# Four channel groups of one block per step of the state-space scan, in a decoder layer on eight cores

## The chip, the cores and the metric

The kernel runs one decoder layer on the 8 cores of one Trainium2 chip. Each core computes 64 of the 512 tokens of the output, from inputs of its own and a weight stream that is the same on every core; the cores do not exchange anything. The metric is the device time of the slowest core in microseconds. Three runs of the kernel before took 831.88, 830.27 and 881.88 us; their median, 831.88 us, is the time before.

## The reference, cut to what matters

The layer has a token-mixing block (sparse attention beside a state-space branch, gated and merged), cross-attention into 256 memory tokens, and a gated feed-forward block. The change touches the state-space branch alone:

```python
# u: (512 tokens, 512 channels) seen as 32 groups of 16 channels; 64 complex states per group
bu_re = einsum('bsgc,gpc->bsgp', ug, bbar_re)      # the drives
bu_im = einsum('bsgc,gpc->bsgp', ug, bbar_im)
x[t]  = a * x[t-1] + bu[t]                         # complex, diagonal, over all tokens
y     = einsum('bsgp,gcp->bsgc', xr, c_re) - einsum('bsgp,gcp->bsgc', xi, c_im) + d_skip * ug
g     = gelu(y);  y_b = g * sigmoid(g @ w_glu + b_glu)
```

The 2048 states are 16 tiles of 128 states (two groups of 16 channels, so 32 channels, each). Four such tiles belong to one block of 128 channels.

## The kernel before, in words

**The stages.** All weights come in one stream of pieces ("units", mostly 1 MB) that SyncE's queue loads in a fixed order into a ring of 7 slots and some areas that become free later. TensorE works through them in the same order: `s` (the state-space input), then `keys` and `q` units in turn, `values` and `ga` in turn, `gb`, two memory units `m`, then `wa` with an `m` after every second unit, `glu`, `wb`, `wo`, the cross-attention, `up` and `down`. A load waits for TensorE to have finished the unit that lay in its slot, and the loads behind it on the queue wait too.

**The state-space steps.** The scan over the last 128 tokens is done in four steps q = 0 to 3, each with 4 of the 16 state tiles. A step consists of: powers of the poles (GpSimd, transposed by TensorE in `s5_turn`), the sum over the tokens before (`s5_past`), the drives (`s5_drive`, TensorE: 8 matmuls with 32 contracted rows and 128 x 128 results), their copy to SBUF by ScalarE (`s5_drive` of ScalarE), then on VectorE `unturn`, `scan` and `turn_back`, the outputs (`s5_out`, TensorE: 8 matmuls with 32 x 66 results) and `keep_y` on VectorE. The four tiles of step q are those that hold channels 32q to 32q+31 of each of the four blocks of 128 channels.

**What sets the order.** Nothing is scheduled at run time: each engine has its list of instructions in written order. On TensorE, tables (`q_jobs`, `ga_jobs`, `gb_jobs`) say after which unit such a step is issued. VectorE's order in the stage that matters here is also written out: `shift(5)`, `unturn(2)`, `normalise(3)`, `split_memory(0)`, `normalise(4)`, `split_memory(1)`, `scan(2)`, `normalise(5)`, `turn_back(2)`, `keep_y(2)`, `memory(1)`, `split_memory(2)`, `unturn(3)`, `split_memory(3)`, `scan(3)`, ... A memory unit on TensorE multiplies high and low parts of its weights; `split_memory(k)` makes the low part of unit k on VectorE (after ScalarE made the high part), so memory unit k cannot start before it. ScalarE's order there is `split_memory(2)`, `s5_drive(3)`, `split_memory(3)`.

**The side banks.** The results of all such side jobs go to two PSUM banks in turn; `fill` takes the next one and waits until its last content was read, `ended` reports it as full, `filled` waits for that, `read` gives it back. From the first memory unit on, one of the two is left for side jobs.

In the trace's names `s_in` is the state-space input of the last 128 tokens, `s_area` the area of all state-space tables, states and drives (so `bank<-s_in,s_area` is a drive and `bank<-s_area` an output `y`), `window` the normalised input of the 66 tokens of this core, `acc` the attention result that `wa` multiplies, `relu`, `score` and `mem_norm` scratch of the memory's norm. L386 is the one line of all matmuls, L423 the transposes, L896, L899 and L902 VectorE's multiply, subtract and add, L931 `split_low`, L1106 the scan, L1485 ScalarE's copy, L849 the loads of the stream.

Of the kernel before, what the change touches and what calls it, by code (L numbers as in the profile page):

```python
# [31 lines left out]
P = 128  # L32
# [10 lines left out]
SB = SSM // P  # L43
GROUPS, GC, GP = 32, 16, 64
# [128 lines left out]
def layer(nc, wstream, xt, memt, params, xrows, gfinal, b_re, b_im, c_re, c_im, rel, onehot, strips, out):  # L173
    ctx = ExitStack()
    with ctx:
# [187 lines left out]
        def _(pe):  # L363
# [100 lines left out]
            def s5_past(q):  # L464
                def job():
                    pe.wait_ge(sem("s_kept"), QT)
                    for n in range(2):
                        copied(pe, f"powers{q}{n}")
                        b = fill(f"past{q}{n}")
                        for j in range(SB):  # L470
                            at = j * P + q * 2 * GC
# [5 lines left out]
            def s5_drive(q):  # L477
                def job():
                    copied(pe, "s_in")
# [9 lines left out]
            def s5_drive_half(q, n):  # L489

                r = slice(2 * GC * q, 2 * GC * (q + 1))
                b = fill(f"drive{q}{n}")
                for j in range(SB):
                    ins = mm(b[:, j * P:(j + 1) * P], bbt[r, n, j, :], s_in[r, j, :], True, True)
                ended(ins, f"drive{q}{n}")

            def s5_out(q):
                def job():
                    pe.wait_ge(sem("states_ready"), q + 1)
                    b = fill(f"y{q}")  # L500
                    r = slice(2 * GC * q, 2 * GC * (q + 1))
                    for j in range(SB):
                        for n in range(2):
                            ins = mm(b[r, j * WIN:(j + 1) * WIN], cc[:, n, j * SB + q, :], xs[:, n, j, :], n == 0, n == 1)
# [151 lines left out]
            q_jobs = {0: [turn_s], 1: [turn_b], 3: [s5_turn(0)], 4: [s5_past(0)], 5: [s5_drive(0)], 6: [s5_turn(1)], 10: [s5_past(1)],  # L656
# [8 lines left out]
            def ga_ready(j):  # L665
                if j == 0:
                    pe.wait_ge(sem("keys_kept"), 1 + KVH)
                else:
# [3 lines left out]
                       6: [s5_drive(1)], 7: [s5_turn(3)], 12: [s5_past(3)]}  # L672
# [10 lines left out]
            def gb_ready(j):  # L683
                if j == 0:
                    pe.wait_ge(sem("q_kept2"), QUERY_MOVES[2])
                else:
# [4 lines left out]
                       9: [logits(4)], 10: [turn_prob(3), weigh(2)], 11: [s5_out(1), s5_drive(2)], 12: [logits(5)],  # L691
                       13: [turn_prob(4), weigh(3)], 14: [turn_prob(5)], 15: [weigh(4)]}
# [1408 lines left out]
```

## Time and profile before

| | |
|---|---|
| runs | 831.88, 830.27, 881.88 us (median 831.88) |
| profiled execution: span of the slowest core, the time that the sums here are made against | 832.2 us |
| spans of the eight cores | 824.0 to 832.2 us |
| TensorE busy | 751.3 us, 90% |
| VectorE, GpSimd, ScalarE busy | 290.2, 205.8, 142.1 us |
| DMA moved | 257.21 MB, mean 309 GB/s |

The page gives the profiled execution's time as its span, 832.2 us, 0.3 us over the median of the three runs. Busy TensorE time includes matmuls that overlap, and a share of 90% over the span does not say which stretch is bound by what. A row of the timeline reads: start, busy us, engine, line, operation, tiles, shapes, count, and in brackets the idle time before it and what ended it. Each fp32 matmul appears as two records, so x16 is 8 matmuls. "issue" in such a bracket is a wait for something that the profile does not name. Rows of windows give, per engine, busy us and the number of instructions, then the granted TensorE clock as a share of 2.4 GHz, the busy share of the DMA engines and GB/s.

### The profile page before, as it was taken

To read this page: it belongs to the slowest core of one execution; us is meant where nothing else is said; L and a number is where in the kernel's file an instruction comes from. 1 tells how busy PE (TensorE), PEld (TensorE's weight loads), DVE (VectorE), ACT (ScalarE), POOL (GpSimd) and SP (SyncE) were. 2 spreads that over 40 slices of the span, in tenths; PEclk is the share of its full clock that TensorE was granted. 3 is DMA by queue.
4 is the path that set the end of the run, shared out by engine and by line. 5 is a ranking of instruction groups with operands and counts; after the bars stand their busy time and mean duration, and the time that the engine had idled before them with its cause. 6 is when DMAs were issued, how large, how long until landed. Compare 5 with 4: busy or idle time off the path is not lost.

```text
span 832.2 us, 19816 instructions; the slowest of 8 cores (824.0 to 832.2 us)
## 1 busy us (share of the span) xinstructions
PE 751.3 (90%) x9052; PEld 413.7 (50%) x9052; DVE 290.2 (35%) x484; ACT 142.1 (17%) x250; POOL 205.8 (25%) x300
## 2 busy tenths in 40 slices
PE   5999999999798889999958999999999999976654
PEld 4877888688677789544533222222222225311111
DVE  6963336676456756511312003012040404200001
ACT  7922211320142314220111001000000000000001
POOL 0987988953205000000000003003030303200000
PEclk9999999999799999999968888888899999999999
DMA  8948878769999798999999998999999999999994
GB/s 263 328 153 235 277 250 275 245 225 328 328 340 307 262 323 300 332 339 341 341 338 336 344 344 305 330 335 330 339 333 342 340 340 337 342 336 346 337 337 182
DMA packets 42116, 257.21 MB, mean 309 GB/s; under 512 B 4816, under 2 KB 4816, under 8 KB 14256
## 3 DMA queue, kind: packets, MB, share of 16 engines
q1 hardware_dynamic: 39888, 250.84, 88.7%
q10 hardware_dynamic: 2144, 5.10, 2.4%
q8 instruction: 71, 1.16, 0.5%
q14 instruction: 13, 0.11, 0.0%
HBM read 254.61 MB, written 1.18 MB: 307 GB/s over the span
## 4 chain that ended last, share of the span: by engine, by line
PE 49%; DMA 12%; DVE 2%; issue 2%; ACT 1%; DVEq 0%; ACTq 0%
PE bank L386 49%; DMA late<-wstream 4%; DMA x_area<-wstream 4%; DMA s_area<-wstream 4%; PE bank L423 1%; DVE s_area L896 0%; DVE ring_parts L931 0%; DVE score L1172 0%; DVE x_area_parts L1180 0%; DVE late L896 0%; DVE s_rows L902 0%; ACT L1482 0%; DVE queries L1416 0%; DVE late L1472 0%; ACT queries L1713 0%
## 5 line engine op out<-in xcount | busy, mean ns | idle before, releaser
L1772 POOL TENSOR_TENSOR relu<-queries,par 128x1024 f32<-128x1024 f32 (+1 forms) x6 | 16.2, 2703 | 406.0 <-DVE queries L906 406.0
L386 PE MATMUL bank<-ring,acc 128*32 128x512 f32 (+1 forms) x960 | 109.0, 598 | 0.0
L1772 POOL TENSOR_TENSOR s_area<-s_area 128x512 f32<-128x512 f32 (+9 forms) x106 | 94.8, 895 | 34.1 <-ACT s_area L1485 26.3
L386 PE MATMUL bank<-window,ring 128*64 128x66 f32 x2816 | 93.4, 226 | 8.1 <-issue 8.1
L386 PEld LDWEIGHTS bank<-window,ring 128*64 128x64 f32 x2816 | 87.7, 140 | 22.4 <-issue 21.3
L386 PE MATMUL bank<-x_area_parts,ring_parts 128*128 128x256 f32 (+1 forms) x352 | 81.9, 344 | 3.4 <-DVE ring_parts L931 2.9
L386 PE MATMUL bank<-s_area,acc 128*32 128x512 f32 (+1 forms) x648 | 75.8, 620 | 0.0
L386 PE MATMUL bank<-ring_parts,x_area_parts 128*128 128x512 f32 x224 | 66.4, 402 | 9.7 <-DVE late_parts L991 9.7
L931 DVE TENSOR_TENSOR ring_parts<-ring,ring_parts 128x1024 fp32r<-128x1024 f32 (+2 forms) x40 | 44.5, 1119 | 69.4 <-ACT ring_parts L1485 69.1
L386 PEld LDWEIGHTS bank<-ring,acc 128*32 128x32 f32 x960 | 31.9, 117 | 70.7 <-issue 66.3
L1437 DVE TENSOR_SCALAR late<-bank,small 128x512 f32<-128x512 f32 (+1 forms) x6 | 4.2, 706 | 175.2 <-PE bank L386 175.2
L386 PEld LDWEIGHTS bank<-x_area_parts,ring_parts 128*128 128x128 f32 x352 | 54.6, 193 | 19.5 <-issue 8.1
L386 PEld LDWEIGHTS bank<-ring_parts,x_area_parts 128*128 128x128 f32 x224 | 42.1, 194 | 18.2 <-issue 9.9
L1485 ACT ACTIVATE ring_parts<-ring 128x1024 fp32r<-128x1024 f32 (+2 forms) x40 | 36.0, 912 | 83.5 <-DMA ring<-wstream 83.5
L386 PEld LDWEIGHTS bank<-s_area,acc 128*32 128x32 f32 x648 | 21.9, 118 | 51.6 <-issue 49.0
L902 DVE TENSOR_TENSOR s_rows<-s_rows,bank 128x512 f32<-128x512 f32 x8 | 5.5, 685 | 119.4 <-PE bank L386 119.3
L386 PE MATMUL bank<-ring,x_area 128*32 128x512 f32 x272 | 32.4, 596 | 14.7 <-DMA ring<-wstream 14.7
L1485 ACT ACTIVATE late<-bank,small 128x512 f32<-128x512 f32 (+1 forms) x12 | 7.8, 652 | 181.2 <-PE bank L386 181.2
L386 PE MATMUL bank<-s_area,x_area 128*32 128x512 f32 x224 | 26.4, 596 | 8.3 <-DMA s_area<-wstream 8.3
L386 PE MATMUL bank<-late,acc 128*32 128x512 f32 (+1 forms) x312 | 33.5, 568 | 0.3 <-DVE acc L896 0.3
L386 PE MATMUL bank<-x_area,acc 128*32 128x512 f32 x264 | 33.5, 660 | 0.0
L386 PE MATMUL bank<-late_parts,ring_parts 128*128 128x512 f32 x80 | 31.6, 394 | 0.0
(264 smaller groups left out, 871.3 us busy)
## 6 DMA issues: line engine op xcount, KB each, us to landing
ring<-wstream SPq DMA_DIRECT2D x110, 1024.0 KB, 10.3
s_area<-wstream SPq DMA_DIRECT2D x49, 1024.0 KB, 19.4
late<-wstream SPq DMA_DIRECT2D x24, 1024.0 KB, 13.3
x_area<-wstream SPq DMA_DIRECT2D x23, 1024.0 KB, 12.5
ring<-wstream SPq DMA_DIRECT2D x24, 512.0 KB, 10.8
keys_area<-wstream SPq DMA_DIRECT2D x11, 1024.0 KB, 10.6
late<-xt SPq DMA_DIRECT2D x16, 256.0 KB, 15.1
ring<-wstream SPq DMA_DIRECT2D x8, 336.0 KB, 9.3
```

The lines of the kernel that those rows point to most:

```text
L386: return nc.tensor.matmul(out_, lhs, rhs, start=start, stop=stop)
L423: ins = nc.tensor.transpose(b[:, i * P:(i + 1) * P], src[:, i * P:(i + 1) * P], ident)
L902: return nc.vector.tensor_tensor(out_, a, b, ALU.add)
L931: nc.vector.tensor_tensor(low(u, n), slots[SLOT[u]][:, 0:n], high(u, n).bitcast(F32), ALU.subtract).then_inc(sem("w_lo"), 1)
L1437: nc.vector.tensor_scalar(rows[:, 1, 0:w], banks[1][:, 0:w], small[:, 93:94], None, ALU.mult).then_inc(sem("up_rows1"), 1)
L1485: return nc.scalar.activation(out_, in_, ACT.Copy, scale=scale)
L1772: return nc.gpsimd.tensor_tensor(out_, a, b, op)
```

## The change

The four state tiles of step q are now those of one block of 128 channels (channels 128q to 128q+127) instead of a quarter of each block. All index expressions follow (`q::SB` becomes `q * SB:(q + 1) * SB`).

- Outputs: the four tiles write four different groups of 32 output partitions, one 66-wide column range, instead of one group of partitions and four column ranges; `keep_y` adds 128 x 66 elements instead of 32 x 264.
- Drives: the four tiles read four different groups of 32 contracted rows. Each bank now takes the real and imaginary drives of two tiles. The matmuls of one step are issued in two halves h = 0 and 1, after two successive units; in a half, tiles h and h + 2 write to the two banks alternately. The first matmul of the second half waits on a semaphore that the first half raised.
- The last step's drives, for which one side bank is left, come in four parts of two matmuls after the `wa` units 0 to 3 instead of two parts of four after unit 0 and after unit 1 with its memory unit.
- Around these, the turn of the powers and, in the `gb` stage, some attention steps move by one unit; ScalarE's copies of the drives and of two of the powers move accordingly.

```diff
-            def s5_drive(q):
+            def s5_drive(q, h):
                 def job():
...
-                    for n in range(2):
-                        copied(pe, ("b_re", "b_im")[n])
-                        b = fill(f"drive{q}{n}")
-                        for j in range(SB):
-                            ins = mm(b[:, j * P:(j + 1) * P], bbt[r, n, j, :], s_in[r, j, :], True, True)
-                        ended(ins, f"drive{q}{n}")
+                    if h == 0:
...
+                        for i in range(2):
+                            open_banks[q, i] = fill(f"drive{q}{i}")
+                    else:
+                        pe.wait_ge(sem("drive_half"), DRIVES[q])
+                    for n in range(2):
+                        for i in range(2):
+                            j = 2 * i + h
+                            r = slice(2 * GC * j, 2 * GC * (j + 1))
+                            at = (2 * h + n) * P
+                            ins = mm(open_banks[q, i][:, at:at + P], bbt[r, n, q, :], s_in[r, q, :], True, True)
+                            if h == 1 and n == 1:
+                                ended(ins, f"drive{q}{i}")
+                    if h == 0:
+                        ins.then_inc(sem("drive_half"), 1)
...
+            def last_drive(i, h):
+
+                if h == 0:
+                    open_banks[3, i] = fill(f"drive3{i}")
+                else:
+                    pe.wait_ge(sem("drive_half"), 4 + i)
+                j = 2 * i + h
+                r = slice(2 * GC * j, 2 * GC * (j + 1))
+                for n in range(2):
+                    at = (2 * h + n) * P
+                    ins = mm(open_banks[3, i][:, at:at + P], bbt[r, n, 3, :], s_in[r, 3, :], True, True)
...
             def s5_out(q):
...
-                    r = slice(2 * GC * q, 2 * GC * (q + 1))
-                    for j in range(SB):
-                        for n in range(2):
-                            ins = mm(b[r, j * WIN:(j + 1) * WIN], cc[:, n, j * SB + q, :], xs[:, n, j, :], n == 0, n == 1)
+                    for n in range(2):
+                        for j in range(SB):
+                            r = slice(2 * GC * j, 2 * GC * (j + 1))
+                            ins = mm(b[r, 0:WIN], cc[:, n, q * SB + j, :], xs[:, n, j, :], n == 0, n == 1)
...
             for k in range(HEADS):
                 feature_unit("wa", k, lambda i: ya[:, i, :], wa_bank, wa_ready)
+                if k < 4:
+                    last_drive(k // 2, k % 2)
                 if k % 2 == 1:
                     memory_unit(M_FIRST + k // 2)
-                if k in (0, 1):
-                    s5_drive_half(3, k)
...
-                read(plus(y[r, :, :], b[r, 0:SB * WIN].rearrange("p (j t) -> p j t", j=SB), y_in[r, :, :]), f"y{q}")
+                read(plus(y[:, q, :], b[:, 0:WIN], y_in[:, q, :]), f"y{q}")
...
-                    read(copy(bu[:, n, :, :], b[:, :].rearrange("p (j t) -> p j t", j=SB)), f"drive{q}{n}")
+                    read(copy(bu[:, :, 2 * n:2 * n + 2, :], b[:, :].rearrange("p (h n t) -> p n h t", h=2, n=2)), f"drive{q}{n}")
```

In the tables, `s5_drive(0)` after `q` unit 5 becomes (0, 0) after 5 and (0, 1) after 6; `s5_drive(1)` after `ga` unit 6 becomes halves after 6 and 7; `s5_drive(2)` after `gb` unit 11 becomes halves after 11 and 12, and `logits(5)` moves from unit 12 to 13, `turn_prob(4)` with `weigh(3)` from 13 to 14, `turn_prob(5)` from 14 to 15.

TensorE, from the output of step 2 to memory unit 3 (`acc` rows are the `wa` units, the pair `x_area_parts,ring_parts` and `ring_parts,x_area_parts` one memory unit). Before:

```order
L386 MATMUL bank<-s_area 32x66 x8
L386 MATMUL bank<-acc,ring 64x66 x32
L386 MATMUL bank<-s_in,s_area 128x128 x4
L386 MATMUL bank<-acc,ring 64x66 x32
L386 MATMUL bank<-x_area_parts,ring_parts 128x256 x12
L386 MATMUL bank<-ring_parts,x_area_parts 128x512 x6
L386 MATMUL bank<-s_in,s_area 128x128 x4
L386 MATMUL bank<-acc,ring 64x66 x32
L386 MATMUL bank<-acc,x_area 64x66 x32
L386 MATMUL bank<-x_area_parts,ring_parts 128x256 x12
```

The same place of the changed kernel:

```order
L386 MATMUL bank<-s_area 32x66 x8
L386 MATMUL bank<-acc,ring 64x66 x32
L386 MATMUL bank<-s_in,s_area 128x128 x2
L386 MATMUL bank<-acc,ring 64x66 x32
L386 MATMUL bank<-s_in,s_area 128x128 x2
L386 MATMUL bank<-x_area_parts,ring_parts 128x256 x12
L386 MATMUL bank<-ring_parts,x_area_parts 128x512 x6
L386 MATMUL bank<-acc,ring 64x66 x32
L386 MATMUL bank<-s_in,s_area 128x128 x2
L386 MATMUL bank<-acc,x_area 64x66 x32
L386 MATMUL bank<-s_in,s_area 128x128 x2
L386 MATMUL bank<-x_area_parts,ring_parts 128x256 x12
```

The last drives stood ahead of the two `wa` units 2 and 3; they now end behind both, directly ahead of memory unit 3.

TensorE, the `gb` stage around step 2 (`window` rows are `gb` units, `keys_area,queries` 128x512 `logits`, 128x128 `weigh`). Before, from unit 11 on:

```order
L386 MATMUL bank<-window,ring 64x66 x32
L386 MATMUL bank<-s_area 32x66 x8
L386 MATMUL bank<-s_in,s_area 128x128 x8
L386 MATMUL bank<-window,ring 64x66 x32
L386 MATMUL bank<-keys_area,queries 128x512
L386 MATMUL bank<-window,ring 64x66 x32
L423 MATMUL bank<-par,late 128x128 x4
```

The same place of the changed kernel:

```order
L386 MATMUL bank<-window,ring 64x66 x32
L386 MATMUL bank<-s_area 32x66 x8
L386 MATMUL bank<-s_in,s_area 128x128 x4
L386 MATMUL bank<-window,ring 64x66 x32
L386 MATMUL bank<-s_in,s_area 128x128 x4
L386 MATMUL bank<-window,ring 64x66 x32
L386 MATMUL bank<-keys_area,queries 128x512
L386 MATMUL bank<-window,x_area 64x66 x32
L423 MATMUL bank<-par,late 128x128 x4
```

`logits(5)`, with which VectorE's `shift(5)` starts, stood behind unit 12 and stands behind unit 13.

## Rows read from the trace of the kernel before

**Rows 1.** Spans and granted clock of the cores, the slowest one.

```profile
core 4: 832.2 us, clock 0.944
```

**Rows 2.** Windows of core 4: us, busy of PE, PEld, DVE, ACT, POOL, clock, DMA share, GB/s.

```profile
188.00:264.00 76.00, 69.03 (x1362) 57.50 (x1360) 42.23 (x94) 16.41 (x31) 22.11 (x46) 0.93 0.99 334
320.00:324.00 4.00, 4.00 (x38) 4.00 (x37) 3.18 (x6) 0.34 (x2) 0.00 (x0) 1.00 0.43 133
324.00:504.00 180.00, 164.46 (x1774) 79.01 (x1776) 37.91 (x69) 25.60 (x47) 0.00 (x0) 0.89 1.00 340
504.00:604.00 100.00, 100.00 (x768) 27.21 (x764) 17.44 (x16) 5.29 (x7) 16.10 (x6) 0.81 0.93 325
```

**Rows 3.** The chain that ended last, in order of time: start us, us, what.

```profile
456.99 264.02 PE bank L386 x2391
721.01 33.48 DMA x_area<-wstream
```

**Rows 4.** Page part 5, the group of the `q`, `ga` and `gb` units.

```profile
L386 PE MATMUL bank<-window,ring 128*64 128x66 f32 x2816 | 93.4, 226 | 8.1 <-issue 8.1
```

**Rows 5.** Timeline of PE around the drives of step 1: start us, us, what.

```profile
172.98 2.09 PE L386 MATMUL bank<-window,ring 128*64 128x66 f32 x64
174.99 2.05 PE L386 MATMUL bank<-s_in,s_area 32*128 32x128 f32 x16
176.97 2.09 PE L386 MATMUL bank<-window,ring 128*64 128x66 f32 x64
```

**Rows 6.** Timeline of PE: eight matmuls on eight tiles, and one full one.

```profile
151.57 1.09 PE L386 MATMUL bank<-kit,queries 64*32 64x512 f32 x16
...
229.58 1.12 PE L386 MATMUL bank<-keys_area,queries 128*128 128x512 f32 x2 [0.33 <-ACT keys_area L1485]
```

**Rows 7.** Timeline of PE from the end of `gb` to memory unit 3.

```profile
263.12 1.12 PE L386 MATMUL bank<-keys_area,queries 128*128 128x512 f32 x2
...
267.75 0.22 PE L386 MATMUL bank<-window,ring 128*64 128x66 f32 x1 [1.49 <-issue]
...
283.56 1.11 PE L386 MATMUL bank<-s_area 128*32 128x66 f32 x16 [1.92 <-DVE s_area L1121]
284.59 2.09 PE L386 MATMUL bank<-acc,ring 128*64 128x66 f32 x64
...
290.54 1.64 PE L386 MATMUL bank<-x_area_parts,ring_parts 128*128 128x256 f32 x12 [0.76 <-DVE ring_parts L931]
...
293.48 1.15 PE L386 MATMUL bank<-s_in,s_area 32*128 32x128 f32 x8
...
300.67 2.93 PE L386 MATMUL bank<-x_area_parts,ring_parts 128*128 128x256 f32 x12 [2.15 <-DVE ring_parts L931]
```

**Rows 8.** Timeline of DVE in the same stretch.

```profile
264.29 0.69 DVE L1254 CUSTOM_DVE_ANT_0 late<-bank,late 128x512 f32<-128x512 f32 x1 [4.57 <-PE bank L386]
...
271.78 0.15 DVE L1262 RECIPROCAL small<-small 128x1 f32<-128x1 f32 x1
275.27 0.35 DVE L1265 TENSOR_SCALAR head_out<-bank,small 128x128 f32<-128x128 f32 x1 [3.33 <-PE bank L386]
...
284.76 0.43 DVE L902 TENSOR_TENSOR y<-bank,y_in 32x264 f32<-32x264 f32 x1 [1.26 <-issue]
...
295.40 2.62 DVE L896 TENSOR_TENSOR s_area<-s_area 128x512 f32<-128x512 f32 x4 [4.92 <-ACT s_area L1485]
...
299.39 1.22 DVE L931 TENSOR_TENSOR ring_parts<-ring,ring_parts 128x1024 fp32r<-128x1024 f32 x1
```

**Rows 9.** Timeline of ACT: the copy of the last drives.

```profile
294.67 0.60 ACT L1485 ACTIVATE s_area<-bank 128x512 f32<-128x512 f32 x1 [6.28 <-PE bank L386]
```

**Rows 10.** Timeline of PE behind a long wait, and the clock then.

```profile
217.43 1.59 PE L386 MATMUL bank<-window,ring 128*64 128x66 f32 x23 [4.85 <-issue]
...
220.96 3.79 PE L386 MATMUL bank<-window,ring 128*64 128x66 f32 x64
```

**Rows 11.** Window as in Rows 2, behind the wait of 4.85 us.

```profile
216.00:220.00 4.00, 2.57 (x27) 1.90 (x27) 0.00 (x0) 0.00 (x0) 0.00 (x0) 0.50 0.98 370
```

More of the change, by code:

```diff
@@ L489, in s5_drive_half @@
-            def s5_drive_half(q, n):
-                r = slice(2 * GC * q, 2 * GC * (q + 1))
-                b = fill(f"drive{q}{n}")
-                for j in range(SB):
-                    ins = mm(b[:, j * P:(j + 1) * P], bbt[r, n, j, :], s_in[r, j, :], True, True)
-                ended(ins, f"drive{q}{n}")
+                    if h == 0:
+                        copied(pe, "s_in")
+                        copied(pe, "b_re")
+                        copied(pe, "b_im")
+                        for i in range(2):
+                            open_banks[q, i] = fill(f"drive{q}{i}")
+                    else:
+                        pe.wait_ge(sem("drive_half"), DRIVES[q])
@@ new lines, in s5_drive @@
+                return job
+            def last_drive(i, h):
[8 more added lines that the diff above has]
+                    ins = mm(open_banks[3, i][:, at:at + P], bbt[r, n, 3, :], s_in[r, 3, :], True, True)
+                if h == 1:
+                    ended(ins, f"drive3{i}")
+                else:
+                    ins.then_inc(sem("drive_half"), 1)
@@ L690, in _ @@
                        5: [turn_prob(0), logits(2)], 6: [turn_prob(1), weigh(0)], 7: [logits(3)], 8: [turn_prob(2), weigh(1)],
-                       9: [logits(4)], 10: [turn_prob(3), weigh(2)], 11: [s5_out(1), s5_drive(2)], 12: [logits(5)],
-                       13: [turn_prob(4), weigh(3)], 14: [turn_prob(5)], 15: [weigh(4)]}
+                       9: [logits(4)], 10: [turn_prob(3), weigh(2)], 11: [s5_out(1), s5_drive(2, 0)], 12: [s5_drive(2, 1)],
+                       13: [logits(5)], 14: [turn_prob(4), weigh(3)], 15: [turn_prob(5), weigh(4)]}
             for k in range(KD):
@@ L1819, in coarse @@
                 def coarse(r):
-                    return hi[:, 2 * r, q::SB, ::-1].unsqueeze(3).to_broadcast(shape)
+                    return hi[:, 2 * r, q * SB:(q + 1) * SB, ::-1].unsqueeze(3).to_broadcast(shape)
                 def fine(r):
-                    return lo[:, 2 * r, q::SB, ::-1].unsqueeze(2).to_broadcast(shape)
+                    return lo[:, 2 * r, q * SB:(q + 1) * SB, ::-1].unsqueeze(2).to_broadcast(shape)
                 re, im = (pw[:, n, :, :].rearrange("p j (h l) -> p j h l", l=LO) for n in range(2))
@@ L1847, in of @@
                 def of(a):
-                    return a[:, :].rearrange("p (j c) -> p j c", c=2 * GC)[:, q::SB, :].unsqueeze(2).to_broadcast(shape)
+                    return a[:, :].rearrange("p (j c) -> p j c", c=2 * GC)[:, q * SB:(q + 1) * SB, :].unsqueeze(2).to_broadcast(shape)
                 vr, vi = vsum[:, 0, :, :, :], vsum[:, 1, :, :, :]
@@ L1911, in coarse @@
                 def coarse(r):
-                    return hi[:, 2 * r + 1, q::SB, :].unsqueeze(3).to_broadcast(shape)
+                    return hi[:, 2 * r + 1, q * SB:(q + 1) * SB, :].unsqueeze(3).to_broadcast(shape)
                 def fine(r):
-                    return lo[:, 2 * r + 1, q::SB, :].unsqueeze(2).to_broadcast(shape)
+                    return lo[:, 2 * r + 1, q * SB:(q + 1) * SB, :].unsqueeze(2).to_broadcast(shape)
                 table = pw if q == 2 else cs
```

26 lines of the change are left out of this document (12 added, 14 removed).

## The prediction

> **What bounds the kernel now.** I read the cores first, then the windows, then the chain of waits, and at last the timelines of the places that the change touches. The slowest core has a span of 832.2 us at a mean clock of 0.944 [rows 1]. The windows show four stages with different limits [rows 2]: from 188 to 264 us the DMA engines are busy 0.99 of the time and TensorE is not (69.03 of 76 us); in a window at 320 the DMA share is only 0.43 while TensorE is full; from 324 to 504 the DMA share is 1.00; from 504 to 604 TensorE is full, at a clock of 0.81, and DMA stands at 0.93. The chain then goes through TensorE to 721 us and through the stream of weights after that [rows 3]. What a saved microsecond is worth follows from this. Ahead of 188 us a faster TensorE frees ring slots earlier and the whole stream moves forward with it. Between 188 and 264 us a saving only makes TensorE wait longer: the wait of 1.49 us at 267.75 is for something unnamed, which in a stretch of full DMA I read as a unit's load [rows 7]. From there to about 324 us TensorE and VectorE set the pace again, and what happens by then is carried by the saturated stream, unchanged, to the end. So I sum shifts at three points: 188, 284 and 324 us. The stages behind are taken as they are: nothing in them is edited.
>
> **Outputs, one step.** Before, the 8 matmuls of an output step hold TensorE from 283.56 to 284.59, 1.03 us, or 0.13 us each [rows 7]. They all write the same group of 32 partitions, so they follow one another. Now four write four groups. What that gives is seen in the dots: eight matmuls of 512 columns on eight tiles are busy 1.09 us, the same as one full matmul of 512 columns, 1.12 us [rows 6]. So I count two rounds of 0.13 us, 0.26 us, and a saving of 0.77 us per step; nothing saved and the whole 1.03 us are the ends.
>
> **Drives, steps 0 to 2.** Before, 8 matmuls take from 174.99 to 176.97, 1.98 us, 0.25 us each, all on one row group [rows 5]. Now pairs stand on two row groups and two banks, so a half of four takes two rounds, 0.5 us. Each half needs one more entry into another tile shape. Its cost is not seen in the rows: the unit ahead of the drives gives way after 2.01 us, less than its busy 2.09 us [rows 5]. Bounds are 0 and the time of one running matmul, 0.23 us [rows 4]; I take 0.1 us, nearer to the row that shows nothing. A step costs 2 x 0.6 = 1.2 us and saves 0.78 us; with no overlap at all it would cost 0.1 to 0.2 us more than before. The Trainium skill (TensorEngine Tiling (Array Packing), Key Properties) speaks against splitting: changing the tile mode drains TensorE. By it, an entry and an exit of 0.23 us for each of the four extra halves that count, less the 0.4 us in my sum, would make it 1.4 us slower than I forecast; the row above shows no such drain.
>
> **Ahead of 188 us** lie the output of step 0 and the drives of steps 0 and 1: 0.77 + 2 x 0.78 = **-2.3 us**. The halves end the drives one unit later, but VectorE takes them up far behind both, after other splits. The output of step 1 and the drives of step 2 lie inside the saturated stretch and count for nothing.
>
> **Between 264 and 284 us.** The output of step 2 waits 1.92 us for VectorE (`turn_back(2)`) [rows 7]. VectorE's chain began with `shift(5)` at 264.29, right behind `logits(5)`, which ended at 264.24 [rows 7, 8]. Without its wait of 3.33 us for TensorE it needs 264.24 to 271.78, then a reciprocal of 0.15 us, then 275.27 to 283.56 [rows 7, 8]: 7.54 + 0.15 + 8.29 = 16.0 us. Now `logits(5)` follows the unit whose load ended the wait at 267.75. That unit ends at 267.97, `logits(5)` takes 1.06 us more (1.12 busy, less the overlap), and the output of step 2 could start at 269.03 + 16.0 = 285.0 instead of 283.56: **+1.5 us**. The steps of TensorE that moved one unit back all end before VectorE asks for them, by about 0.1 us at the tightest, `weigh(4)`. If the 3.33 us wait stayed as well, +4.8 us would be the upper end; -1.9 us (the wait gone) the lower.
>
> **From the output of step 2 to memory unit 2.** TensorE waits 0.76 us for VectorE's split, 290.54 [rows 7]. VectorE's part starts with the addition at 284.76, of 264 columns and 0.43 us [rows 8]. It starts 0.77 us earlier relative to the output's start, and with 66 columns on all partitions I give it 0.2 us less (between 0 and 0.43). TensorE has 0.2 us less than before of work there (two parts of 0.6 us instead of one of 1.15 us plus nothing), and still arrives first. **-1.0 us**.
>
> **From memory unit 2 to memory unit 3**, the step that decides. Before: the second half of the last drives follows memory unit 2 at 293.48; ScalarE copies it at 294.67, VectorE starts `unturn(3)` at 295.40 and `split_memory(3)` at 299.39, and TensorE, having done `wa` units 2 and 3 meanwhile, waits 2.15 us and starts memory unit 3 at 300.67 [rows 7 to 9]. From the end of the drives (294.63) that is 6.04 us. On VectorE and ScalarE the order is unchanged, so the split of unit 3 still stands behind `unturn(3)`, and that behind the last drive. But the last drive is now issued behind `wa` unit 3, directly ahead of memory unit 3. The two units no longer cover the 6.04 us: TensorE stands still for all of it. Between the two memory units' starts there will be 2.94 us of unit 2, two `wa` units of 2.01 us [rows 5], two parts of two drives on one row group each, 0.6 us, and 6.04 us: 14.2 us instead of 10.13 us: **+4.1 us**. The bounds are the extra parts alone, +0.1 us, and 4.5 us with the drains.
>
> **The clock.** Behind the wait of 4.85 us at 217.43 the granted clock is 0.50, i.e. 1.2 GHz [rows 10, 11], and a unit takes 3.79 us instead of 2.09 us, after 23 records at 1.59 us instead of 0.75 us: 2.5 us lost. Behind 2.15 us memory unit 3 already shows 2.93 us where unit 2 shows 1.64 us: 1.3 us lost [rows 7]. A wait of 6 us I put at the first price: **+1.3 us** more (0 to 2.5 us). Then the output of step 3 saves its 0.77 us ahead of `glu`: **-0.8 us**.
>
> **Sum:** -2.3 + 1.5 - 1.0 + 4.1 + 1.3 - 0.8 = **+2.8 us**, against the profiled 832.2 us: 835.0 us. The median of the runs is 0.3 us below the profile, so I say 834.7 us. ScalarE's copies keep their 512 columns each and I cost their new order of reading at nothing: its own waits ahead of them are 6.28 us at the last one [rows 9]; if it took longer there it would add one for one.
>
> **The rivals.** (A) *The savings arrive and the moved work costs nothing*, because the loads are the limit at 284 to 324 us too, so that TensorE's stall falls where it would wait anyway. For it: the DMA engines are full from 324 us on; against it: the share of 0.43 at 320 us, where the queue waits for TensorE [rows 2]. It gives 832.2 - 2.3 - 1.0 - 0.8 = 828.1 us. (B) *The row groups don't overlap* for drives of 32 rows and 128 columns, whose time may be that of loading weights. The dots of rows 6 have narrow tiles and can't exclude it. Each of drives 0 and 1 then loses 0.78 us of saving and up to 0.2 us: 836.9 us. (C) *The clock stays down*, which ends on the other side. The 6 us stall before memory unit 3 drops TensorE to 1.2 GHz; its work up to `glu`, some 22 us of short matmuls with pauses, runs at half clock throughout instead of the first 5 us, and adds up to 20 us: about 854 us. It decides over 2% from about 14 us of further low clock. Against it: the clock is back at 1.00 soon behind both waits, as the unit times of rows 7 and 10 tell on either side. (D) *The change doesn't do what it says*: the halves run back to back with the neighbours but nothing overlaps, outputs either; then +2.8 + 1.9 + 2.3 = 839.2 us.
>
> **How the numbers follow.** I give my forecast 0.60 (831.5 to 838.5), A 0.19, B 0.11, C 0.04, D 0.03, and 0.03 for anything else. The range from 827 to 841 takes in A, B and D and the single bounds of the `shift(5)` chain and of the clock (their upper ends together, +4.5 us, give 839.5 us), and leaves out C. 2% is 16.6 us, about what a measurement of this kernel can tell from no change. All cases but C are within it: faster by over 2% 0.01, within 0.94, slower 0.05.
>
> **What will show it.** Drives of steps 0 to 2: each half about 0.5 us between the starts of its neighbours; more than 0.9 us speaks for B. Outputs: about 0.3 us; 1.0 us speaks for D. The output of step 2 starts about 16 us behind the end of `logits(5)`, with TensorE waiting 1 to 2 us. Ahead of memory unit 3 TensorE waits about 6 us for L931 instead of 2.15 us, and the clock falls to 0.50 behind it. TensorE ahead of 188 us is 2.3 us earlier at the same unit; the end of `glu` is 2 to 3 us later, and the end with it. If the 6 us wait is there but the end of the kernel has not moved, the step "what happens by 324 us is carried to the end" is wrong. If the wait is not there, my reading of the written order is.

## The result and the profile after

The changed kernel takes 839.02 us (median of 8 runs, 836.22 to 842.42), the kernel before 832.88 us beside it (median of 8 runs). The ratio is 1.0073, with a 95% interval of 1.0048 to 1.0097: slower by 0.7%, well below 2%. Executions in which one die ran disturbed, longer at a lower clock, are left out of this ratio and of all those below.

Cores and die of the profiled execution (span, granted clock), to be laid beside [rows 1]:

```profile
core 4: 836.8 us, clock 0.944
die 0 (median of its cores): 831.3 us, clock 0.974
die 1 (median of its cores): 835.2 us, clock 0.945
```

Its slowest core is the same core 4 at the same mean clock, 4.6 us longer. The mean of the eight spans went from 828.25 to 833.0 us. Shifts of single cores scatter widely (at `glu` from 2.1 us earlier to 7.8 us later), so core 4 is used below for how a place looks, and the mean of the eight cores for how much it shifts.

Windows of core 4, with the columns of [rows 2]:

```profile
188.00:264.00 76.00, 68.82 (x1431) 57.06 (x1430) 44.25 (x98) 16.33 (x31) 27.61 (x50) 0.96 0.99 332
320.00:324.00 4.00, 4.00 (x36) 3.92 (x34) 3.52 (x7) 0.00 (x0) 0.00 (x0) 1.00 0.80 260
324.00:504.00 180.00, 163.21 (x1738) 78.56 (x1740) 37.81 (x69) 25.92 (x48) 0.00 (x0) 0.88 0.97 330
504.00:604.00 100.00, 100.00 (x800) 27.58 (x796) 17.45 (x16) 5.29 (x7) 16.09 (x6) 0.85 0.94 324
```

The stages have the same limits as before; on core 4 the DMA share from 324 to 504 us is now 0.97, not 1.00. TensorE's busy time fell from 751.3 to 747.1 us, and the kernel became slower all the same: the loss is waiting.

Timeline of TensorE of core 4, output of step 2 to memory unit 3, which answers to [rows 7]:

```profile
280.59 0.44 PE L386 MATMUL bank<-s_area 128*32 128x66 f32 x16 [1.99 <-DVE s_area L1143]
280.96 2.09 PE L386 MATMUL bank<-acc,ring 128*64 128x66 f32 x64
282.98 0.71 PE L386 MATMUL bank<-s_in,s_area 32*128 32x128 f32 x4
283.62 2.09 PE L386 MATMUL bank<-acc,ring 128*64 128x66 f32 x64
...
286.63 1.68 PE L386 MATMUL bank<-x_area_parts,ring_parts 128*128 128x256 f32 x12 [0.29 <-DVE ring_parts L953]
...
292.29 2.09 PE L386 MATMUL bank<-acc,x_area 128*64 128x66 f32 x64
294.30 0.71 PE L386 MATMUL bank<-s_in,s_area 32*128 32x128 f32 x4
301.04 2.93 PE L386 MATMUL bank<-x_area_parts,ring_parts 128*128 128x256 f32 x12 [6.03 <-DVE ring_parts L953]
```

The last row holds the main reading: TensorE stands for 6.03 us, where it stood for 2.15 us before, and what ends the wait is VectorE's split of the weights (L953, L931 before). The wait is 6.03 or 6.04 us on all eight cores, and memory unit 3 takes 2.93 us behind it, as at [rows 7] of before, instead of 1.64 us. Before, only four cores (0, 1, 4, 7) showed 2.79 to 2.93 us there, and four showed 1.64 to 1.66 us.

What VectorE (first fence) and ScalarE (second fence) did in that time, beside [rows 8, 9]:

```profile
281.15 0.23 DVE L924 TENSOR_TENSOR y<-bank,y_in 128x66 f32<-128x66 f32 x1 [0.62 <-issue]
...
295.77 2.62 DVE L918 TENSOR_TENSOR s_area<-s_area 128x512 f32<-128x512 f32 x4 [9.20 <-ACT s_area L1506]
...
299.76 1.22 DVE L953 TENSOR_TENSOR ring_parts<-ring,ring_parts 128x1024 fp32r<-128x1024 f32 x1
```

```profile
295.05 0.60 ACT L1506 ACTIVATE s_area<-bank 128x512 f32<-128x512 f32 x1 [8.07 <-PE bank L386]
295.54 2.94 ACT L1506 ACTIVATE ring_parts<-ring 128x1024 fp32r<-128x1024 f32 x3
```

In order: the last drive at 294.30, ScalarE's copy at 295.05, `unturn(3)` at 295.77, the split at 299.76, the memory unit at 301.04. VectorE waits 9.20 us for the copy. The split behind it needs nothing of the drives, and nor does ScalarE's high part of the same weights, which stands behind the copy (295.54).

The loads stood still for a part of that time too. Window of core 4, with the columns of [rows 2], first before, then after:

```profile
300.00:320.00 20.00, 19.33 (x328) 17.71 (x328) 13.54 (x27) 3.92 (x7) 0.00 (x0) 0.91 0.94 326
```

```profile
300.00:320.00 20.00, 18.96 (x325) 17.00 (x326) 13.26 (x26) 3.93 (x7) 0.00 (x0) 0.84 0.65 226
```

The DMA share falls from 0.94 to 0.65; over the eight cores it is 0.82 to 0.97 before and 0.61 to 0.77 after.

Timeline of TensorE around the two halves of the drives of step 2, to be laid beside [rows 5]:

```profile
253.79 0.44 PE L386 MATMUL bank<-s_area 128*32 128x66 f32 x16
254.73 0.71 PE L386 MATMUL bank<-s_in,s_area 32*128 32x128 f32 x8 [0.50 <-DVE y L924]
255.37 0.51 PE L386 MATMUL bank<-window,ring 128*64 128x66 f32 x9
...
258.01 0.71 PE L386 MATMUL bank<-s_in,s_area 32*128 32x128 f32 x8
258.65 2.09 PE L386 MATMUL bank<-window,ring 128*64 128x66 f32 x64
```

A half of four matmuls takes 0.64 us between the starts of its neighbours (258.01 to 258.65), an output step 0.37 us (280.59 to 280.96) instead of 1.03 us. The 0.50 us in the second row was not foreseen by the prediction: the first half opens both side banks at once, and one of them still holds the output of step 1, which VectorE has not read yet. It lies in the stretch of full DMA (0.99 from 188 to 264 us).

### The profile page after: what moved, and what is told of

Same layout as the page of the kernel before. It is cut to its first block, busy times and chain, and to the rows that moved or that the text cites. A ratio compares the mean times of both kernels' runs of the same rounds, so it can differ in the third digit from the quotient of the medians.

```text
span 836.8 us, 19816 instructions; the slowest of 8 cores (827.5 to 836.8 us)
## 1 busy us (share of the span) xinstructions
PE 747.1 (89%) x9052; PEld 408.5 (49%) x9052; DVE 291.4 (35%) x484; ACT 141.6 (17%) x250; POOL 206.0 (25%) x300
## 3 DMA queue, kind: packets, MB, share of 16 engines
q8 instruction: 71, 1.16, 0.6%
## 4 chain that ended last, share of the span: by engine, by line
PE 50%; DMA 12%; DVE 2%; issue 2%; ACT 0%; DVEq 0%; ACTq 0%; SPq 0%
PE bank L386 50%; DMA late<-wstream 4%; DMA x_area<-wstream 4%; DMA s_area<-wstream 4%; PE bank L423 1%; DVE s_area L918 0%; DVE ring_parts L953 0%; DVE score L1193 0%; DVE x_area_parts L1201 0%; DVE late L918 0%; DVE s_rows L924 0%; ACT L1503 0%; DVE queries L1437 0%; DVE late L1493 0%; ACT queries L1734 0%
## 5 line engine op out<-in xcount | busy, mean ns | idle before, releaser
L386 PE MATMUL bank<-ring,acc 128*32 128x512 f32 (+1 forms) x960 | 107.1, 590 | 0.0
L1793 POOL TENSOR_TENSOR s_area<-s_area 128x512 f32<-128x512 f32 (+9 forms) x106 | 98.6, 930 | 32.6 <-ACT s_area L1506 24.8
L386 PE MATMUL bank<-s_area,acc 128*32 128x512 f32 (+1 forms) x648 | 73.3, 602 | 0.0
L953 DVE TENSOR_TENSOR ring_parts<-ring,ring_parts 128x1024 fp32r<-128x1024 f32 (+2 forms) x40 | 45.1, 1137 | 63.5 <-ACT ring_parts L1506 63.2
```

Source lines behind the costliest of these rows:

```text
L386: return nc.tensor.matmul(out_, lhs, rhs, start=start, stop=stop)
L953: nc.vector.tensor_tensor(low(u, n), slots[SLOT[u]][:, 0:n], high(u, n).bitcast(F32), ALU.subtract).then_inc(sem("w_lo"), 1)
L1793: return nc.gpsimd.tensor_tensor(out_, a, b, op)
```

## The experiments

To place a shift, I read when the same instruction starts on each of the eight cores and take the mean. "Glu" is the first matmul of `glu`, at 318.68 us before and 321.91 us after.

### The last drives put back (two runs, on the same chip at different times)

```diff
-                if k < 4:
-                    last_drive(k // 2, k % 2)
+                if k < 2:
+                    last_drive(0, k)
                 if k % 2 == 1:
                     memory_unit(M_FIRST + k // 2)
+                if k == 1:
+                    last_drive(1, 0)
+                    last_drive(1, 1)
```

> The changed kernel, but the last step's second bank of drives (parts (1,0) and (1,1)) is issued directly behind memory unit 2, as before, instead of behind the wa units 2 and 3. Theory 1 (the loss comes from the 6.04 us chain from the last drive to memory unit 3, which lost its cover of two wa units): TensorE waits about 2.1 us instead of 6.03 us ahead of memory unit 3, the clock is back sooner, glu starts about 4.5 us earlier in its profile (near 317.5 us as a mean of the eight cores, where the changed kernel has 321.9), and the median falls by as much, to about 834 to 835 us. Theory 2 (what is lost ahead of glu is hidden by the saturated loads, and the kernel is slower for something behind glu, such as the clock in the cross-attention): glu starts earlier, but the time stays within 1.5 us of 839 us.

Measured: 1.0021 (0.9966 to 1.0076). The same kernel again, for a narrower interval:

> The changed kernel with the last step's drives as before (one half after wa unit 0, the other directly behind the first memory unit of that stage), once more, for a narrower interval. If the place of the last drives is the whole loss, the ratio to the kernel before is 0.998 to 1.002 and VectorE's chain ahead of memory unit 3 leaves TensorE 1.5 to 2.5 us of waiting, glu starting 1 to 2 us earlier than in the kernel before. If the loss comes from elsewhere in the change (drives in two groups of rows, the gb steps moved), the ratio stays at 1.004 to 1.008.

Measured: 1.0024 (0.9982 to 1.0066). Timeline of TensorE of the second run, core 4, from the drives put back:

```profile
293.03 1.47 PE L386 MATMUL bank<-s_in,s_area 32*128 32x128 f32 x8
294.43 2.09 PE L386 MATMUL bank<-acc,ring 128*64 128x66 f32 x64
...
300.53 2.93 PE L386 MATMUL bank<-x_area_parts,ring_parts 128*128 128x256 f32 x12 [2.15 <-DVE ring_parts L956]
```

The wait is 2.14 or 2.15 us on all cores of both runs, to the hundredth that of [rows 7], and glu starts at 316.90 and 317.64 us, 1.8 and 1.0 us earlier than before and 5.0 and 4.3 us earlier than with the change. So the place of the last drives makes the whole growth of the wait, from 2.15 to 6.03 us. The time is less clear: 1.0024 lies between what was expected if this place were the whole loss (0.998 to 1.002) and if it were not (1.004 to 1.008), and both intervals take in 1.000 as well as the 1.0045 that the change itself has further down. The run in which all is moved (below) is what tells them apart.

### The split ahead of the last step's work (changed kernel, and kernel before)

```diff
             split_memory(2)
+            split_memory(3)
             unturn(3)
-            split_memory(3)
             scan(3)
```

and on ScalarE likewise, `split_memory(3)` ahead of `s5_drive(3)`.

> The changed kernel with its TensorE order as it is, but VectorE does split_memory(3) ahead of unturn(3), and ScalarE split_memory(3) ahead of its copies of the last drives. Theory 1: the wait of 6.03 us ahead of memory unit 3 vanishes (under 0.5 us), with it the fall of the clock there; unturn(3), scan(3) and turn_back(3) then run beside memory unit 3 and wa units 4 and 5. glu starts 6 to 7.5 us earlier than in the changed kernel (mean near 315 us) and the median falls to 831.5 to 833.5 us, under the kernel before. Theory 2: the wait vanishes but the time stays at 837 to 840 us. A third outcome: memory unit 4 or the output of step 3 waits for VectorE instead (split_memory(4) stands behind scan(3) and turn_back(3)), which would give back 1 to 4 us.

> The kernel before with the same move of split_memory(3) ahead of unturn(3) on VectorE and ahead of the copies of the last drives on ScalarE. Theory 1: the wait of 2.15 us ahead of memory unit 3 vanishes together with the cold clock behind it (1.3 us), so the kernel is 2 to 3.5 us faster than before: about 829.5 to 831 us. It also tells what is left to the regrouping itself: if the changed kernel with the same move is faster than this one by 2 to 3 us, the savings of the regrouping (drives, outputs) arrive; if they are equal, they don't. Theory 2: no difference to before.

Measured: 1.0047 (0.9989 to 1.0104) for the changed kernel, 0.9983 (0.9954 to 1.0011) for the kernel before. Timeline of TensorE of the first, core 4:

```profile
305.80 0.68 PE L386 MATMUL bank<-acc,ring 128*64 128x66 f32 x15 [0.46 <-issue]
310.24 2.93 PE L386 MATMUL bank<-x_area_parts,ring_parts 128*128 128x256 f32 x12 [3.75 <-DVE ring_parts L953]
```

The wait ahead of memory unit 3 is gone, and 3.75 us stand ahead of memory unit 4 instead (3.33 to 4.49 us over the cores). VectorE's chain behind the late drive (`unturn`, `scan`, `turn_back`, then `split_memory(4)`) is as long as before; moving one split past it hands the wait to the next one. Glu starts at 321.19 us, only 0.7 us earlier than in the changed kernel, where 6 to 7.5 us were expected if no other wait came up. In the kernel before, the same move takes the 2.15 us away, and glu starts at 317.14 us, 1.5 us earlier; the time was expected to fall by 2 to 3.5 us, and its interval reaches from 3.8 us less to 0.9 us more.

### The two row groups one after the other

```diff
-                    for n in range(2):
-                        for i in range(2):
+                    for i in range(2):
+                        for n in range(2):
```

> The changed kernel, but in each half of the drives of steps 0 to 2 the two matmuls of one row group follow each other (real and imaginary), so neighbours no longer stand on different row groups except once. If row groups overlap only when neighbours differ, a half grows from 0.64 us towards 4 x 0.25 = 1.0 us between the starts of its neighbours, less one overlap; if they don't overlap at all and the 0.64 us has another reason, it stays 0.64 us. The whole kernel changes by at most 1.5 us (two steps ahead of the saturated loads, at most 0.7 us each).

Measured: 1.0043 (1.0006 to 1.008). Timeline of TensorE, core 4, the second half of the drives of step 0:

```profile
97.10 0.72 PE L386 MATMUL bank<-s_in,s_area 32*128 32x128 f32 x8
97.75 2.09 PE L386 MATMUL bank<-window,ring 128*64 128x66 f32 x64
```

A half still takes 0.65 us. That is the result which the expectation tied to "no overlap"; but this run changed only the order within a half, and the order turned out to be of no account, so it could not take an overlap away. That four matmuls on two row groups and two banks are faster than four on one is shown by other rows. Eight records that alternate or follow on two row groups take 0.64 to 0.65 us; eight in two parts of one row group each, the second of which waits on the semaphore of the first, take 1.40 us (293.03 to 294.43 in the run above); eight of one row group in the kernel before take 1.09 us (293.48 to 294.57), sixteen 1.98 us [rows 5]. With two rounds of eight at 1.09 us against one of sixteen at 1.98 us, a group costs 0.2 us once and 0.22 us for each fp32 matmul that has to wait its turn (an estimate from these two rows; 0.2 + 2 x 0.22 = 0.64 us is also what a half takes). Whether it is the second row group or the second bank that lets them overlap, no run here separates.

### The change again, and the gb steps put back

```diff
-                       ... 12: [s5_drive(2, 1)],
-                       13: [logits(5)], 14: [turn_prob(4), weigh(3)], 15: [turn_prob(5), weigh(4)]}
+                       ... 12: [s5_drive(2, 1), logits(5)],
+                       13: [turn_prob(4), weigh(3)], 14: [turn_prob(5)], 15: [weigh(4)]}
```

> The changed kernel once more, unedited, so that it is measured on the same chip as the versions beside it. Both theories: 1.005 to 1.010 times the kernel before, with 6.03 us of wait ahead of memory unit 3 on every core. As a mean of the eight cores, glu starts at 321 to 323 us and the span is 832 to 834 us.

> The changed kernel with the attention steps of the gb stage where they stood before: logits(5) behind unit 12, turn_prob(4) and weigh(3) behind 13, turn_prob(5) behind 14, weigh(4) behind 15. My prediction gave 1.5 us of loss to this move at the start of the output of step 2. If it is so, that start comes 1 to 1.5 us earlier than in the changed kernel (mean near 280.2 us instead of 281.5) and everything behind it too, glu near 320.5 us. If the move costs nothing, because VectorE's wait for TensorE there shrinks by as much as its start is late, the output of step 2 starts at 281 to 282 us and the time is that of the changed kernel.

Measured, on one chip: 1.0045 (1.0029 to 1.0062) for the change, 1.005 (1.0034 to 1.0065) with the steps put back. The change again has 6.03 us of wait on all eight cores. With the steps back the output of step 2 starts at 281.62 us; 280.2 us was expected if the move cost 1.5 us, and the changed kernel has 281.50 us. Counted from the start of `s5_past(3)`, where the traces already differ by a microsecond, the cores take 84.31 us in the mean with the change, 83.69 us with the steps back, 84.04 us before. The traces of the other experiments narrow this: six traces with the steps moved have 84.0 to 84.7 us (mean 84.4), four without have 83.4 to 84.0 us (mean 83.7). So the move costs about 0.7 us there, and nothing of it is seen in the time.

### Nothing left to wait for

In the changed kernel the drives are put back as above; `split_memory(3)` goes ahead of `unturn(3)` on VectorE and ahead of the copies of the last drives on ScalarE; and on VectorE `split_memory(4)` goes ahead of `turn_back(3)`. The kernel before gets the same moves of VectorE and ScalarE. On VectorE:

```diff
             split_memory(2)
+            split_memory(3)
             unturn(3)
-            split_memory(3)
             scan(3)
+            split_memory(4)
             turn_back(3)
-            split_memory(4)
```

> The changed kernel with its last drives back behind memory unit 2, split_memory(3) ahead of unturn(3), and split_memory(4) between scan(3) and turn_back(3) (ScalarE: split_memory(3) ahead of the copies of the last drives). In the run with the split of unit 3 alone moved, TensorE then waited 4.48 us ahead of memory unit 4. Theory 1: no wait ahead of memory unit 3 or 4 is over 0.5 us, glu starts 7 to 8 us earlier than in the changed kernel (mean of the cores near 314 us), the mean span falls from 833 to about 825.5 us, and the time to about 829 us, the fastest of all so far. If something behind glu rules (theory 2), it stays over 834 us.

> The kernel before with the same moves of VectorE and ScalarE: split_memory(3) ahead of unturn(3), split_memory(4) between scan(3) and turn_back(3). It has the same order of the last drives as the version beside it, so the difference between the two is the regrouping alone (overlapping drives and outputs, and the gb stage moved by one unit). If the regrouping's savings arrive as forecast, this one starts glu 2 to 3 us later than the version beside it (mean near 316.5 us) and takes 2 to 3 us more; if they are lost in the saturated stretch, both are equal within 1 us.

Measured, on the same chip as the two above: 0.9993 (0.9978 to 1.0007) and 0.9996 (0.9982 to 1.001). The first does not overlap with the 1.0029 to 1.0062 of the change beside it, and the second shows that the moves of VectorE and ScalarE alone are worth nothing in the kernel before. So the place of the drives, with what VectorE does around them, is the loss in the time too. And the two are equal: with the waits out of the way, grouping the four tiles of one block instead of four blocks is worth nothing that these runs can measure. What was expected beyond that did not come: glu at 314 us and the fastest time of all, 829 us. Glu starts at 316.87 and 317.16 us, no earlier than with the drives alone put back (316.90), and the median is 834.37 us. Timeline of TensorE of the first, core 4:

```profile
310.93 0.63 PE L386 MATMUL bank<-acc,keys_area 128*64 128x66 f32 x14
314.06 2.41 PE L386 MATMUL bank<-acc,keys_area 128*64 128x66 f32 x50 [2.50 <-issue]
```

Memory units 3 and later wait for VectorE no more, but a new wait of 2.50 us stands inside a `wa` unit, with 50 of its 64 records left. It is there on seven of the eight cores (0.16 to 3.05 us), on all eight of the kernel before with the same moves (0.74 to 2.32 us), and on six with the one split moved (0.23 to 1.87 us); in the kernel before, unedited, it is on none. So it takes back a good part of what the moves gained up to `glu`. "issue" is a wait for something the profile doesn't name. I had taken such waits for loads. But TensorE's program waits for a load only ahead of a unit's first matmul, so a load would hold a unit's start, not its fifteenth record.

### What the unnamed waits are

The kernel before with 32 more records on TensorE ahead of 188 us:

```diff
-                    for j in range(SB):
+                    for j in [j for j in range(SB) for _ in range(3 if q == 0 else 1)]:
```

> The kernel before, with the 8 matmuls of the output of step 0 issued three times over (each time from the start, so the result is the same): 32 records more on TensorE, some 2 us ahead of 188 us, and nothing else. It tells apart what the unnamed ('issue') waits of TensorE between 210 and 270 us are. In the kernel before, core 4, they stand at 217.43 us with 23 of a gb unit's 64 records left, at 246.77 with 1 left and at 253.98 with 16 left, 127 records or a multiple apart. Theory 1 (the wait is for a block of TensorE's own instructions, every 127 records or so): the same waits now fall 32 records earlier in the program: 55 left instead of 23, 33 left instead of 1, 48 left instead of 16. Theory 2 (the wait is for a piece of the unit's load): the waits stay at 23, 1 and 16 left of the same units. Theory 3 (neither): places without a rule. Time: 0 to 2 us more than before.

Measured: 858.0 us in the one execution, beside a median of 840.08 us. One execution gives no ratio, so nothing is read from this time. Timelines of TensorE: the kernel before, core 4,

```profile
246.77 0.27 PE L386 MATMUL bank<-window,ring 128*64 128x66 f32 x1 [0.95 <-issue]
...
253.98 0.69 PE L386 MATMUL bank<-window,ring 128*64 128x66 f32 x16 [0.84 <-issue]
```

and with the 32 records, core 4, then core 3:

```profile
216.27 3.17 PE L386 MATMUL bank<-window,ring 128*64 128x66 f32 x55 [3.08 <-issue]
...
245.84 1.21 PE L386 MATMUL bank<-window,ring 128*64 128x66 f32 x33 [1.33 <-issue]
...
267.66 1.16 PE L386 MATMUL bank<-window,ring 128*64 128x66 f32 x33 [1.44 <-issue]
```

```profile
254.25 1.62 PE L386 MATMUL bank<-window,ring 128*64 128x66 f32 x48 [0.61 <-issue]
```

The waits with 23 [rows 10], 1 and 16 records left now have 55, 33 and 48 left: each stands exactly 32 records earlier in the program. So does the wait of 1.49 us at 267.75 [rows 7], which had 1 record left and now has 33 (1.44 us). They belong to places in TensorE's own instruction list, not to data. In the trace of the change four such waits on core 4 stand 125, 128 and 127 records apart (249.68 to 270.10 us). With a weight load for each record that is about 254 instructions. The page's list of DMA queues has a queue for them:

```profile
q8 instruction: 71, 1.16, 0.6%
```

71 packets, 1.16 MB in all, are 16 KB each. That the waits are for these packets is an inference from the spacing and from this row; that they come every 127 records or so and move with the count is shown. The Trainium skill (Runtime: NRT & Kernel Launch, Instruction fetch mechanics) says that instructions are fetched in 16 KiB blocks of 256; spacing and packet size agree. It also says that the fetch is hidden by the rate of issue. Here, in stretches where the DMA share is 0.98 to 0.99 [rows 2, 11], waits of up to 4.85 us [rows 10] stand at those places; if they are the fetches, they are not hidden here, and the measurement decides.

## Why the prediction was right or wrong

The step that decides, the growth of the wait ahead of memory unit 3, was right in mechanism and size, and so were the sign and the size at `glu`. Two early steps were too large, and one wait was misread. That 2.8 us met 3.23 us at `glu` is in part luck: by the table the first line is 0.7 us too large a saving and the second 1.2 us too large a loss, and the two nearly cancel. The median came out 6.1 us up, not 2.8 us; in the second measurement of the change the interval is 2.4 to 5.2 us, and 2.8 us lies in it. Shifts of the mean over the eight cores, from one trace of each kernel:

| stretch | predicted | measured |
|---|---|---|
| to `s5_past(3)`, about 198 us | -2.3 | -1.56 |
| from there to the output of step 2 | +1.5 | +0.27 |
| to memory unit 3 (-1.0 + 4.1) | +3.1 | +3.36 |
| to `glu` (+1.3 - 0.8) | +0.5 | +1.16 |
| at `glu` | +2.8 | +3.23 |
| from `glu` to the end | 0 | +1.5 |
| span, mean of the cores | +2.8 | +4.75 |

One pair of traces doesn't fix such shifts to a microsecond. All kernels with the regrouping are the same up to `s5_past(3)`, and seven traces of them have that mark at 197.2 to 198.4 us (mean 197.8); the three of the kernel before and its variants have it at 198.7 to 199.1 us (mean 198.8). By these the first line is -1.1 us.

- **Ahead of 188 us**: the price was nearly right (a half 0.64 us for 0.6 us, an output 0.37 us for 0.26 us: 4 x 0.04 + 0.11 = 0.27 us less saved, so 2.0 us). Of these 1.1 to 1.6 us arrive. On core 4 the dots at 165 us, which wait for ScalarE's `relu`, wait 1.47 us instead of 0.80 us, so 0.67 us saved by TensorE is given back there. The step that failed is "a faster TensorE frees ring slots earlier and the whole stream moves forward with it": TensorE waits for other engines there too.
- **188 to 264 us, the wait of 1.49 us at 267.75** [rows 7], "read as a unit's load", was misread: it moves with the instruction count, from 1 record left to 33. In the changed kernel the place fell into `logits(5)` itself (1.88 us, at 263.25). That the saving counted for nothing there was right in this sense: 0.27 us between the two marks.
- **264 to 284 us**, +1.5 us: mis-sized. The output of step 2 came 16.75 us behind the end of `logits(5)` (263.84 to 280.59 on core 4; 16.0 us said), with TensorE waiting 1.99 us, as said. But the 1.5 us assumed that the wait of 1.49 us, taken for a load, would stand ahead of `logits(5)` as before. The steps put back are worth about 0.7 us.
- **To memory unit 3**: right in mechanism and size. 6.03 us of wait for 6.04 us, split and `unturn(3)` in the order read, the addition at 0.23 us (0.2 us less than 0.43 us), 0.29 us of wait ahead of unit 2. The runs with the drives put back (2.15 us) show that it is this edit. One reading beside it was off and changed nothing: TensorE has not "0.2 us less" of work between the start of the output and unit 2 but about 0.5 us less (0.66 us saved in the output, 0.2 us added by the second part), and still arrives first.
- **The clock**, +1.3 us: right in kind, too small as a mean. On core 4, where the first half of unit 3 already took 2.93 us before, it costs 0.9 us (the second half, at 303.76 us, takes 2.76 us instead of 1.85 us). On the four cores that had 1.64 to 1.66 us before, and so were at the full clock, it costs more: with all that stands between, 2.4 to 3.3 us from unit 3 to `glu`, once the 0.66 us saved in the output of step 3 (0.77 us said) is left out. The mean over the eight cores is 1.82 us, and 1.82 - 0.66 = 1.16 us stands where +0.5 us was said.
- **Carried unchanged**: neither confirmed nor refuted to the microsecond. In this pair of traces the cores lose 2.3 us more in the mean from `glu` to the start of the feed-forward block, and get 0.8 us of it back by the end. But `glu` to the end takes 508.0 to 509.3 us in four traces from one chip, 511.3 to 511.7 us in three from another, and 514.2 us in the second run with the drives put back; the kernel before has 509.6 us and the change 511.1 us. A difference of 1.5 us between two traces lies within that. On core 4, where `glu` is only 0.5 us late and the span 4.6 us longer, the trace shows where it is lost: at the clock in the cross-attention. The window 440 to 448 us, first before, then after:

```profile
440.00:448.00 8.00, 6.08 (x60) 1.85 (x60) 1.63 (x4) 0.00 (x0) 0.00 (x0) 0.96 0.98 348
```

```profile
440.00:448.00 8.00, 6.08 (x60) 2.50 (x55) 1.63 (x4) 0.00 (x0) 0.00 (x0) 0.50 1.01 343
```

  The granted clock is 0.96 in the one and 0.50, 1.2 GHz, in the other; 24 records at the start of that stretch take 5.35 us instead of 2.78 us, behind a wait of 1.93 us before and 1.92 us after. Nothing ties this to the change. The same 24 records take over 4 us on 10 of 24 cores in three traces with the 6 us wait, and on 29 of 48 in the six traces without a long wait ahead of memory unit 3 or 4 (4 of 8 in the kernel before). So these traces don't show that the 6 us wait makes the low clock there more likely. The second measurement of the change and the two other kernels that keep the 6.03 us have 1.0045, 1.0043 and 1.005, which is 3.6 to 4.2 us; the first has 1.0073, with an interval that overlaps with theirs. The 2 us between them are not shown to be more than scatter.

Rival B (no overlap, 836.9 us) and D (839.2 us) come nearer to the measured 839.02 us than my 834.7 us, but their mechanism did not happen: halves of 0.64 us, outputs of 0.37 us. A did not happen either: the wait is not one that TensorE would have had anyway, since taking it away brings the time back. Nor were the loads the limit there, as A has it: their queue stood still more than before (a DMA share of 0.65 instead of 0.94 from 300 to 320 us). C did not happen: 2.93 and 2.76 us of slow matmuls behind the wait, and a clock of 1.00 at 320 us. A fixed 0.2 us for a group of small matmuls is seen, and with it the drives ahead of 188 us still save 0.7 us a step (1.98 to 2 x 0.64 us). The rule of the Trainium skill (TensorEngine Tiling (Array Packing), Key Properties), that a change of the tile mode drains TensorE, fits with that 0.2 us, but the 1.4 us that I drew from it for the sum are not seen. That a drain is what costs the 0.2 us is not shown.

What stays open: whether an earlier `glu` is carried to the end. The five runs without the long wait start `glu` 1.0 to 1.8 us earlier than the kernel before, which is 0.9978 to 0.9988, and their times are 0.9983, 0.9993, 0.9996, 1.0021 and 1.0024. The first fits; the next two have intervals that just reach down to 0.9978 and 0.9982; the last two lie on the other side, with intervals of 0.4 to 0.6% either way. Open too is what sets the lower clock in the cross-attention on one core and not on another.

## What to carry to other kernels

When a step is split or moved by a unit, look first at what stands behind it in the written order of the engine that consumes it. Here the drives became cheaper on TensorE, but the split of the next weights stood in line behind the last of them, and two units that had covered its 6 us no longer did; moving that one split only handed the wait to the next one. And an unnamed wait is placed by counting: if it falls inside a unit, and at equal distances in instructions, it is not that unit's load. Last, before a microsecond between two traces is explained, the same stretch should be read in other traces of the same code: here it moved by a microsecond or more where nothing had been changed.

## What the runs showed of the hardware

- Small fp32 matmuls (32 contracted rows, 128 x 128 results) on two row groups and two banks run side by side, whichever order the four are issued in: 0.64 and 0.65 us for a half, against 1.09 us for as many on one row group. Matmuls that write four column groups of 32 overlap as well: eight 66-column matmuls on four groups take 0.37 us, on one group 1.03 us.
- With the DMA engines busy 0.98 to 0.99 of the time, TensorE stops at places 125 to 128 records apart in its instruction list, for up to 4.85 us. Where a wait for VectorE is taken away close by, such a wait takes its place: 2.50 us in the run with all moved, 1.87 us (313.29 us, core 4) in the kernel before with the split moved, 127 records behind the one at 304.26 us.
- The 6 us wait put every core of four traces at 2.93 us for memory unit 3. The 2.15 us wait left 1.64 to 1.68 us on 13 of 24 cores of three traces and gave 2.60 to 2.93 us on the other 11.
